# Sparse-attention query heads: transposes and values of a head pair one tile later, and that branch merged last

**Profile.** The page is one execution under the profiler, slowest core; times in us unless marked ns, Lnnn a source line. Parts: engine busy times, 40 slices in busy tenths (PEclk is TensorE's granted clock), DMA queues, the critical chain, the costliest instruction groups (busy, mean ns, idle before and its releaser), DMA issues.

```text
span 2253.7 us, 41938 instructions
## 1 busy us (share of the span) xinstructions
PE 2198.8 (98%) x14959; PEld 2165.7 (96%) x14959; DVE 1241.4 (55%) x1922; ACT 919.4 (41%) x1551; POOL 131.1 (6%) x181
## 2 busy tenths in 40 slices
PE   5999999999999999999999999999999999999998
PEld 4999999999989999999999999999999999999998
DVE  5544755455554444443445566655666566656665
ACT  5433443333343333232333344444444444444454
POOL 3211410000220000000000000000000000000000
PEclk8999999999999999999999999999999999999999
DMA  5755554655435555454556555455544555455543
GB/s 177 226 166 155 148 162 126 151 140 129 113 97 140 155 154 150 133 149 134 143 155 186 149 149 149 122 157 160 150 137 143 158 149 144 139 163 149 149 132 123
DMA packets 620231, 332.90 MB, mean 148 GB/s; under 512 B 17781, under 2 KB 616557, under 8 KB 618993
## 3 DMA queue, kind: packets, MB, share of 16 engines
q1 hardware_dynamic: 616273, 315.64, 50.3%
q0 software_dynamic: 3584, 10.81, 1.6%
q10 hardware_dynamic: 288, 5.24, 0.6%
HBM read 322.29 MB, written 9.37 MB: 147 GB/s over the span
## 4 chain that ended last, share of the span: by engine, by line
PE 93%; DVE 3%; ACT 2%; issue 1%; DMA 1%; POOL 0%; DVEq 0%; ACTq 0%; POOLq 0%; SPq 0%
PE bank L538 30%; PE bank L540 29%; PE bank L539 29%; PE bank L554 4%; PE bank L551 2%; DVE w_lo L1311 1%; DMA mem_tokens<-in_mem_prompt 0%; DMA hT<-xT_scratch 0%; ACT w_hi L928 0%; ACT probs_prompt L1142 0%; DVE x_scaled L1366 0%; DVE probs_prompt L1662 0%; ACT squares_unused L941 0%; DVE probs_prompt L1678 0%; ACT conv L1227 0%
## 5 line engine op out<-in xcount | busy, mean ns | idle before, releaser
L538 PE MATMUL bank<-xn_hi,w_hi 128*128 128x320 f32 (+1 forms) x3088 | 959.3, 311 | 5.7 <-issue 2.9
L540 PE MATMUL bank<-xn_hi,w_lo 128*128 128x320 f32 (+1 forms) x3088 | 954.9, 309 | 5.3 <-issue 5.3
L539 PE MATMUL bank<-xn_lo,w_hi 128*128 128x320 f32 (+1 forms) x3088 | 954.9, 309 | 0.0
L1311 DVE TENSOR_TENSOR w_lo<-w_raw,w_hi 128x1024 fp32r<-128x1024 f32 x626 | 750.9, 1237 | 362.3 <-ACT w_hi L928 358.4
L928 ACT CAST w_hi<-w_raw 128x1024 fp32r<-128x1024 f32 x626 | 630.7, 1047 | 181.8 <-PE bank L540 168.5
L538 PEld LDWEIGHTS bank<-xn_hi,w_hi 128*128 128x128 f32 x3088 | 582.2, 189 | 13.7 <-issue 10.5
L539 PEld LDWEIGHTS bank<-xn_lo,w_hi 128*128 128x128 f32 x3088 | 582.2, 189 | 0.2
L540 PEld LDWEIGHTS bank<-xn_hi,w_lo 128*128 128x128 f32 x3088 | 582.1, 188 | 0.0
L538 PE MATMUL bank<-y_hi,w_hi 128*128 128x320 f32 x704 | 218.1, 310 | 5.0 <-DVE y_lo L1804 4.9
L539 PE MATMUL bank<-y_lo,w_hi 128*128 128x320 f32 x704 | 217.3, 309 | 0.0
L540 PE MATMUL bank<-y_hi,w_lo 128*128 128x320 f32 x704 | 217.3, 309 | 0.0
(11 more groups left out here) (358 smaller groups left out, 2137.9 us busy)
## 6 DMA issues: line engine op xcount, KB each, us to landing
w_raw<-in_w_in SPq DMA_DIRECT2D x208, 512.0 KB, 4.0
w_raw<-in_w_up SPq DMA_DIRECT2D x176, 512.0 KB, 4.5
w_raw<-in_w_down SPq DMA_DIRECT2D x64, 512.0 KB, 4.0
w_raw<-in_w_branch SPq DMA_DIRECT2D x48, 512.0 KB, 4.0
w_raw<-in_w_mem_kv SPq DMA_DIRECT2D x32, 512.0 KB, 4.8
w_raw<-in_w_out SPq DMA_DIRECT2D x32, 512.0 KB, 4.4
w_raw<-in_w_down SPq DMA_DIRECT2D x64, 192.0 KB, 3.4
decays<-gate_scratch POOLq DMA_DIRECT2D x16, 208.0 KB, 5.5
```

The source lines that it names most:

```text
L538: pe.matmul(out, h, hi[:, k0 + k, c0:n], start=un == 0 and k == 0, stop=False)
L539: pe.matmul(out, h, lo[:, k0 + k, c0:n], start=False, stop=False)
L540: last = pe.matmul(out, l, hi[:, k0 + k, c0:n], start=False, stop=un == len(units) - 1 and k == nk - 1)
L1311: dve.tensor_tensor(wlo[:, pl.slot(j), :, :], raw[:, pl.slot(j), :, :], f32(whi[:, pl.slot(j), :, :]), ALU.subtract).then_inc(w_lo, 1)
```

**Starting point.**

| | before |
|---|---|
| time, median of 3 (lowest to highest) | 2251.48 us (2249.54 to 2251.85) |
| profiled execution: time, span | 2255.26 us, 2253.7 us |
| TensorE matmuls busy | 2198.8 us, 98% of the span |
| VectorE, ScalarE busy | 1241.4 us (55%), 919.4 us (41%) |
| chain that ended last | PE 93%, DVE 3%, ACT 2%, issue 1%, DMA 1% |
| low part of one unit (L1311), mean | 1237 ns |
| high part of one unit (L928), mean | 1047 ns |

**Computes.**

```python
qa = partial_rope(aq.reshape(B, T, A_HEADS, A_DH), pos)        # 8 query heads, 2 kv heads, head dim 128
...
s = jnp.einsum('bqjgd,bqnjd->bqjgn', qg, k_sel) * (A_DH ** -0.5)
s = jnp.where(valid[:, :, None, None, :], s, NEG)
p = jax.nn.softmax(s, axis=-1)
o = jnp.einsum('bqjgn,bqnjd->bqjgd', p, v_sel)                  # branch B
...
branches = jnp.stack([branch_a, branch_b, branch_c], axis=2)    # mLSTM, sparse attention, memory attention
proj = jnp.einsum('btnc,ncd->btnd', branches, w_branch)         # w_branch: 3 x 1024 x 2048
gates = jax.nn.sigmoid(gt.reshape(B, T, N_BRANCH, D_MODEL))
merged = jnp.sum(gates * proj, axis=2)
return merged @ w_out, ...
```

**Patch.** On TensorE the transposes of a pair move from the tile after its scores to one tile later, ahead of the next pair's scores, and the values follow a tile after that. ScalarE and VectorE follow the new order; `q_probs` comes after the tile's rotation shuffle, and `q_masked` no longer waits for `q_pt`. In the merge, the three branches are multiplied in the order 0, 2, 1, with the last pair's values behind the first of them; weights are loaded in the same order.

```diff
--- before.py
+++ after.py
@@ -76,6 +76,8 @@
 XW = X_I + CH
+
+BRANCHES = (0, 2, 1)
 
 C_ID, C_ONE, C_TRI = 0, 128, 256
 C_COS128, C_SIN128, C_COS64, C_SIN64 = (384 + n * T for n in range(4))
@@ -485,8 +487,8 @@
                 for n in range(4):
                     for b in range(3):
                         load_tile(pl, 9 * n + 2 * b, w_in, i * (4 * P) + (O_G + b * D + n * P))
-                    for b in range(3):
-                        load(pl, 9 * n + 6 + b, w_br[b][:, :, ds(i * (4 * P) + n * P, P)])
+                    for m, b in enumerate(BRANCHES):
+                        load(pl, 9 * n + 6 + m, w_br[b][:, :, ds(i * (4 * P) + n * P, P)])
             with sp.Fori(0, KT // 2) as i:
                 pl = place(U_O, T_O, i, 4, 2)
                 for e in range(2):
@@ -838,11 +840,11 @@
                 elif t == 1:
                     a_values(MH - 1)
                 elif t % 2 == 0:
+                    if t > 2:
+                        q_probsT(t // 2 - 2)
                     q_scores(t // 2 - 1)
-                    if t > 2:
-                        q_values(t // 2 - 2)
-                else:
-                    q_probsT(t // 2 - 1)
+                elif t > 4:
+                    q_values(t // 2 - 2)
 
             def merge_tiles(pl, stages):
                 for n in range(4):
@@ -851,11 +853,13 @@
                         if n == 0 and stages:
                             for stage, i in stages[b]:
                                 stage(i)
-                    for b in range(3):
+                    for m, b in enumerate(BRANCHES):
                         if n == 0 and b == 1 and stages:
                             pe.wait_ge(q_lo, AH // 2)
-                        multiply(pl, 6 * n + 3 + b, [(9 * n + 6 + b, bhi[b], blo[b], 0, UK)], T)
-            merge_tiles(place(U_G, T_G), (((q_scores, 3), (q_values, 2)), ((q_probsT, 3),), ((q_values, 3),)))
+                        multiply(pl, 6 * n + 3 + m, [(9 * n + 6 + m, bhi[b], blo[b], 0, UK)], T)
+                        if n == 0 and m == 0 and stages:
+                            q_values(3)
+            merge_tiles(place(U_G, T_G), (((q_probsT, 2), (q_scores, 3)), ((q_values, 2),), ((q_probsT, 3),)))
             with pe.Fori(1, KT // 4) as i:
                 merge_tiles(place(U_G, T_G, i, 36, 24), ())
 
@@ -1176,10 +1180,10 @@
                     a_dens(MH - 1, 32 * (MH - 1))
                 elif e == 0:
                     if i > 1:
-                        q_his(i - 2)
+                        q_pTs(i - 2)
                     q_exps(i - 1)
-                else:
-                    q_pTs(i - 1)
+                elif i > 1:
+                    q_his(i - 2)
 
             def merge_tiles(i, stages):
                 pl = place(U_G, T_G, i, 36, 24)
@@ -1194,12 +1198,14 @@
                                 stage(j)
                     for b in range(3):
                         split(pl, 9 * n + 6 + b)
+                        if n == 0 and b == 0 and stages:
+                            q_his(3)
                     act.wait_ge(m_sum, i * 4 + (n + 2))
                     act.activation(mghi[:, i * 4 + n, :], acc[:, :], ACT.Copy, scale=0.5).then_inc(m_hi, 1)
             act.wait_ge(q_rope, AH)
             act.wait_ge(a_out, 32 * MH)
             act.wait_ge(b_vo, 32)
-            merge_tiles(0, (((q_his, 2), (q_exps, 3)), ((q_pTs, 3),), ((q_his, 3),)))
+            merge_tiles(0, (((q_pTs, 2), (q_exps, 3)), ((q_his, 2),), ((q_pTs, 3),)))
             with act.Fori(1, KT // 4) as i:
                 merge_tiles(i, ())
 
@@ -1656,8 +1662,6 @@
 
             def q_masked(i):
                 dve.wait_ge(q_sc, i + 1)
-                if i:
-                    dve.wait_ge(q_pt, i)
                 for e in range(2):
                     dve.scalar_tensor_tensor(pp[:, e, :], M[e][:, 0:KEYS], P ** -0.5, msk[:, 0:KEYS], ALU.mult, ALU.add)
                 own.did(dve.scalar_tensor_tensor(ps[:, :], M[2][:, 0:SS], P ** -0.5, msk[:, KEYS:KEYS + SS], ALU.mult, ALU.add))
@@ -1691,8 +1695,6 @@
                 split(pl, 2 * t, 2 * t + 1)
                 if t == 0:
                     a_decay(MH - 1, 1)
-                elif t >= 2 and e:
-                    q_probs(i - 1)
                 dve.wait_ge(bank_read[pl.bank(t)], pl.bank_read(t))
                 if t:
                     dve.wait_ge(q_rope, t)
@@ -1704,6 +1706,8 @@
                     if t == 2:
                         a_los(MH - 1)
                     q_masked(i - 1)
+                if t >= 2 and e:
+                    q_probs(i - 1)
                     if i > 1:
                         q_los(i - 2)
 
@@ -1715,20 +1719,22 @@
                         if n == 0 and stages:
                             for stage, j in stages[b]:
                                 stage(j)
-                    for b in range(3):
-                        t = 6 * n + 3 + b
-                        split(pl, 9 * n + 6 + b)
-                        dve.wait_ge(w_used, pl.through(9 * n + 6 + b))
-                        if b == 0:
+                    for m, b in enumerate(BRANCHES):
+                        t = 6 * n + 3 + m
+                        split(pl, 9 * n + 6 + m)
+                        if n == 0 and m == 1 and stages:
+                            q_los(3)
+                        dve.wait_ge(w_used, pl.through(9 * n + 6 + m))
+                        if m == 0:
                             dve.wait_ge(m_lo, i * 4 + (n + 1))
 
                         bank = pl.bank(t)
-                        dve.scalar_tensor_tensor(gtmp[:, :] if b else acc[:, :], th[:, b, :], 1.0, G[bank][:, 0:T],
+                        dve.scalar_tensor_tensor(gtmp[:, :] if m else acc[:, :], th[:, b, :], 1.0, G[bank][:, 0:T],
                                                  ALU.add, ALU.mult).then_inc(bank_read[bank], 1)
                         dve.wait_ge(bank_read[bank], pl.bank_read(t))
-                        if b:
+                        if m:
                             add = dve.tensor_tensor(acc[:, :], acc[:, :], gtmp[:, :], ALU.add)
-                            if b == 1:
+                            if m == 1:
                                 own.did(add)
                                 own.settle()
                             else:
@@ -1738,7 +1744,7 @@
                                              ALU.mult, ALU.subtract).then_inc(m_lo, 1)
             dve.wait_ge(a_out, 32 * MH)
             dve.wait_ge(b_vo, 32)
-            merge_tiles(0, (((q_masked, 3), (q_los, 2)), ((q_probs, 3),), ((q_los, 3),)))
+            merge_tiles(0, (((q_masked, 3),), ((q_probs, 3), (q_los, 2)), ()))
             with own.loop(1, KT // 4, 4) as i:
                 merge_tiles(i, ())
```

**Effect.** Run time stayed within half a per cent, down by 0.36%.

| | before | after |
|---|---|---|
| time, median (14 runs each, taken in turn) | 2251.68 us | 2244.86 us |
| ratio to before, 95% interval | | 0.9964 [0.9956, 0.9972] |
| span of the profiled execution | 2253.7 us | 2244.1 us |
| TensorE matmuls busy, count | 2198.8 us, 14959 | 2196.7 us, 14959 |

The kernel is 0.36% faster, which is 8.1 us by the ratio.

A forecast was written before the change was run, and what follows sets the result against it. The prediction took TensorE to bound the kernel: 6.6 us of waits plus 2.7 us of clock removed, 9.3 us, less 1.8 us for two new waits, net 7.5 us, giving 2244.0 us, range 2240.5 to 2248.5.

The forecast's parts named there:

- The waits removed: TensorE's four waits before the transposes of probabilities, 6.6 us in all, should go with a second tile ahead of them.
- The clock: TensorE's granted clock falls behind the long 3.4 us wait; its whole loss, put at 2.7 us, should go.
- The new wait at query tile 4: Query stage, when tile 3 ends: tile 4 waits for its first low parts of weights, 0.9 us lost.
- The new wait in the merge: Behind the last values: one 3.5 us branch tile covers about 4.4 us of ScalarE and VectorE work, 0.9 us lost.
- The rival for slower: Softmax chain delays even tiles' weights 2 us each; merge wait passes 3 us, lowering clock: about 2256 us; slower 0.03.

**Why the prediction was right, and the term that it mis-sized.**

The prediction was 2244.0 us, 7.5 us under before; measured were 2244.86 us and, by the ratio, 8.1 us less.

**The main cause.** TensorE no longer stands still while VectorE and ScalarE finish the softmax of a head pair, and its clock no longer falls behind the longest of those waits. In the traces the stage from the first scores to the end of the first merge column shrank by 8.53 us: 5.54 us are waits (6.60 us before, 1.06 us after), and the other 2.99 us are in the main the clock. With four waits put back into the changed kernel and no step of TensorE moved (on VectorE the division went back ahead of the shuffle), that stage took 97.86 us against 97.72 us before the change and 89.19 us with it, and the whole kernel ran at 0.9999 of the time before. The waits in it came to 7.06 us against 6.60 us before the change, so some 0.3 us of the gain may lie in the new places of the steps.

**The waits removed.** The prediction took the whole 6.6 us as gone, since a second weight tile of 7 us now lies between softmax and transposes. That held: no transpose waits any more.

**The clock.** It put 2.7 us on the fall of the clock behind the 3.4 us wait, and expected waits of 1 us to leave the clock alone. The stage of the kernel before had 2.99 us that are not waits. With only the first wait put back (3.33 us) the granted clock fell to 0.76 again, and the stage lost 2.67 us beyond the wait; three waits of 1.17 us added to that cost only themselves. So the term was right within 0.3 us; whether the 0.3 us between 2.99 and 2.67 are clock or the order of the steps stays open. The level is the lower one of 1.2 GHz: matmuls of 320 columns start 0.27 us apart there and 0.15 us apart at 2.4 GHz. The Trainium skill, page "TensorE: Matmul & The Clock Gate", section "Wait — 56ns, not 53.3ns?", has matmuls starting N / 1.2 GHz apart at the low level; for 320 columns that is an estimate of 0.267 us, and the traces agree with 0.27 us.

**The new wait at query tile 4.** The prediction gave 0.9 us, read from when the first low part of the weights would be ready; it measured 0.85 us.

**The new wait in the merge, mis-sized.** The prediction also gave 0.9 us to the wait for the sparse branch's low part; it measured 0.21 us. It had put the work behind the last values at 4.4 us, against one branch tile of 3.5 us. Both sides of that sum were off. The chain measured 3.9 us, from the end of the last values at 678.60 to the branch's first matmul at 682.50, and the branch tile hid 3.7 us of it, as its last matmul ended at 682.30. The whole durations of the chain's six instructions are 0.59 + 0.27 + 1.05 + 1.22 + 0.68 + 0.28 = 4.09 us. Instructions that follow each other on one engine overlap in the profile by 0.1 us or so, which adding up whole durations counts twice; no row shows the other 0.3 us of the 4.4. Timeline of ScalarE and VectorE in the kernel after:

```profile
678.62 0.59 ACT L1160 CAST branch_hi<-bank 128x512 fp32r<-128x512 f32 x1 [3.47 <-PE bank L556]
679.10 0.27 ACT L1161 CAST branch_hi<-bank 128x128 fp32r<-128x128 f32 x1
...
681.57 0.68 DVE L1688 TENSOR_TENSOR branch_lo<-bank,branch_hi 128x512 fp32r<-128x512 f32 x1
```

This wait makes 0.7 us of the difference between the 7.5 us predicted and the 8.53 us of the stage, and the clock most of the rest.

**What the merge order is for.** The prediction counted it as one term and did not say what would happen without it. Alone, on the kernel before, it showed no gain (ratio 0.9993, interval 0.9983 to 1.0004; stage 97.74 us against 97.72 us). But with the query stage changed and the branches in the old order, TensorE waited 3.9 us for the sparse branch and the clock fell again, and the kernel ran at 0.9990 of the time before instead of 0.9964. The stage then took 94.26 us. So the later transposes bring 3.46 us of the 8.53 us alone, and the other 5.07 us only together with the merge order, which brings nothing without them.

**The rival for slower** was a softmax chain that delays the weights of the even tiles by 2 us each. It did not come: no tile but tile 4 waited for weights. That the values behind the odd tiles covered the later start of the scores is the prediction's reason, which no run tested. The long wait in the merge with a lower clock behind it, which this rival also had, did show when the branches kept their old order: 3.9 us of waiting, and 1.37 us more.

**What to carry to other kernels.**

When a tuned kernel's main engine waits for a side chain, add up the chain and compare it with the work that hides it; give it one more tile of cover where it is longer, and follow the same steps to the end of the stage, since the last pair needs the cover too. Price a wait on TensorE with what the clock does behind it: here 3.3 us of waiting cost nearly twice its length, and 1.2 us only itself. To show that waits are the cause, put the waits back and leave the steps of the waiting engine in place.

**What the runs showed of the hardware that was not expected.**

The fall of the clock behind a wait has no fixed price. Beyond the waits the stage lost 2.99 us in the kernel before, 2.67 us with the first wait put back and 2.67 us with four waits put back; the longest wait was 3.42, 3.33 and 3.33 us. In all three TensorE started again at the low clock and kept it for 5.8, 5.8 and 5.3 us, by the distance between the starts of its matmuls. Behind the longest wait of all, 3.91 us in the kernel with the branches in the old order, the loss was only 1.37 us: TensorE worked for 0.8 us at the high clock before it fell, and ran at the low one for 3.4 us.

The division by the sum became twice as slow for three of the four pairs in the kernel after: it now runs while GpSimd rotates the next head. Rows of the view by tile (duration ns least/median/most), the kernel after and, below it, the kernel with one wait back, where the division stands ahead of the shuffle that starts GpSimd:

```profile
L1682 DVE TENSOR_SCALAR probs_prompt<-probs_prompt,q_stats x16: 282/345/919, 608.4 to 665.2; 128x128 f32<-128x128 f32 x8, 128x256 f32<-128x256 f32 x8
```

```profile
L1684 DVE TENSOR_SCALAR probs_prompt<-probs_prompt,q_stats x16: 278/316/349, 609.5 to 671.9; 128x128 f32<-128x128 f32 x8, 128x256 f32<-128x256 f32 x8
```

Timeline of VectorE and of GpSimd in the kernel after:

```profile
608.43 2.21 DVE L1682 TENSOR_SCALAR probs_prompt<-probs_prompt,q_stats 128x128 f32<-128x128 f32 x4
610.56 0.86 DVE L1683 TENSOR_SCALAR probs_sample<-probs_sample,q_stats 128x320 f32<-128x320 f32 x1
...
664.49 1.01 DVE L1682 TENSOR_SCALAR probs_prompt<-probs_prompt,q_stats 128x128 f32<-128x128 f32 x4
```

```profile
608.40 0.86 POOL L1940 TENSOR_TENSOR q_swapped<-q_swapped,shape_consts 32x320 f32<-32x320 f32 x1 [6.99 <-DVE q_swapped L1702]
```

The slowest of these VectorE instructions, 0.92 us, is about as long as one of GpSimd's beside it. For the last pair, where GpSimd is idle, the four took 1.01 us. The Trainium skill, page "SBUF — State Buffer", section "Who interferes with whom", says that VectorE and GpSimd share one pair of ports, that a tensor_scalar can take it, and that whoever comes second waits until the other's instruction has ended; the trace agrees. TensorE lost nothing by it: it waits for no division in the kernel after, as the transposes come a tile later.

The reverse shows too. With one wait back, the division is over before GpSimd starts, but GpSimd's first instruction now starts just behind two low parts of weights on VectorE, and takes 2.90 us instead of 0.86:

```profile
611.25 2.34 DVE L1319 TENSOR_TENSOR w_lo<-w_raw,w_hi 128x1024 fp32r<-128x1024 f32 x2
...
611.41 2.90 POOL L1943 TENSOR_TENSOR q_swapped<-q_swapped,shape_consts 32x320 f32<-32x320 f32 x1 [8.41 <-DVE q_swapped L1706]
```
